# Reordering the start of a two-layer trunk: ada_w beside half of x, two channel blocks per quarter

## The chip, the cores and the metric

The kernel runs on all 8 cores of one Trainium2 chip. Each core computes one of the 8 sequences of the batch and shares nothing with the others but the weights it reads. The metric is the device time in microseconds of the slowest core.

## The reference

Input is x (8 sequences of 2048 tokens, 1024 channels, float32) and one condition vector c per sequence. Two layers follow, each of the form x + gate(c) * Mixer(RMSNorm(x) * (1 + scale(c)) + shift(c)). The change touches the first layer only:

```
shift, scale, gate = split(silu(c) @ ada_w + ada_b, 3)
h = rms_norm(x, g) * (1 + scale) + shift
val, glu_gate, z = split(h @ w_in, 3)             # 1024 -> 3 x 1024
u = val * sigmoid(glu_gate)
u = causal depthwise convolution of u over tokens, 31 taps, + bias
u = silu(layer_norm(u))
x = x + gate * ((u * silu(z)) @ w_out)
```

The second layer is dilated sliding-window attention with three head groups; it makes up two thirds of the time and is untouched.

## The kernel before, in words

Everything is written out by hand: five programs, one per engine, ordered by semaphores. DMA goes through two queues: SyncE's hardware queue (x, the convolution's intermediate products, biases, the output), and GpSimd's software queue, which also casts from float32 to bf16 (all weights). The DMAs of a queue are issued in program order.

x stays in SBUF as 16 tiles of 128 tokens x 1024 channels (512 KB each). Four tiles form a quarter of 512 tokens.

**The start.** SyncE issues the 16 tiles of x one behind the other (line 359). GpSimd issues the first block's weights and taps, then for each quarter does its share of the normalisation (`norm_scale`, line 1307) and behind each of the first two quarters issues four of the eight 512 KB parts of ada_w (`load_ada`, line 1328) that give shift and scale. Per quarter ScalarE squares the four tiles and takes the root (`norm_stats`, line 761; lines 751 and 758), VectorE takes the reciprocal and scales two tiles (`norm_rstd`, line 936), GpSimd the two others (line 1316), into one of two buffers xn0. TensorE transposes them in 8 groups of 4 (`transposes`, line 442; line 461), through PSUM banks 4 to 7, and VectorE copies each group to hT (line 989). When all four quarters are through, TensorE computes shift and scale with 128 matmuls of two columns (`modulation`, line 414), and hT is multiplied and shifted in place by `hT_scale`: six of a quarter's eight 128-channel parts by VectorE (line 996), two by ScalarE (line 790). The first quarter is scaled before the projection loop, the others in its first three steps.

**The projection loop.** Step n of 32 projects one channel block of 128 (value and gate, 16 matmuls, `ag_tile`, lines 473 and 485) for one quarter. Block cc and quarter r are n // 4 and n % 4. ScalarE takes the sigmoid of the gate half (line 803), VectorE the product into one of four buffers ub (line 1036), SyncE writes that to DRAM (line 365) and, when a block is complete, reads it back with tokens reordered (line 382, at the steps in READ_AT, 4 cc + 5). A convolution tile (12 small matmuls, `conv_tile`, lines 489 and 502) runs CONV_LAG = 9 steps behind its projection, on Toeplitz matrices that VectorE (line 1018) and GpSimd (line 1351) build from the taps. VectorE adds the bias (line 1045). In steps 32 to 40, TensorE projects z tiles (`z_tile`, line 533) beside the last convolution tiles; then come the remaining z tiles, the layer norm's diagonal matmuls (line 522) and the output projection.

**Weights.** There are two slots wsl for the blocks' weights. GpSimd loads block cc + 2 into the slot of block cc when that has been projected (`load_w`, lines 1331 and 1334), ahead of its odd tap matrix of block cc; in blocks 4 and 5 a part of ada_w for the gate (line 1304) is loaded behind the tap matrix; then the taps of block cc + 2 and one block's z weights (line 1373).

## Time and profile before

| | us |
|---|---|
| three runs, median (lowest to highest) | 1194.72 (1193.24 to 1195.62) |
| profiled execution, time | 1194.52 |
| its span on the slowest core (core 5) | 1192.8 |
| spans of the eight cores | 1177.6 to 1192.8 |
| TensorE busy | 1101.9 (92%) |
| VectorE busy | 838.4 (70%) |
| ScalarE busy | 742.9 (62%) |
| GpSimd busy | 260.3 (22%) |

The profile is of one execution. A span runs from the first to the last instruction of a core; the execution's time has 1.7 us around it. PE is TensorE, PEld its weight loads, DVE VectorE, ACT ScalarE, POOL GpSimd, SP SyncE; a q behind a name is the engine's sequencer or DMA queue. In a row of the timeline stand the start, the duration, the engine, the line of the kernel, the operation, what it writes and reads, and how many instructions are merged in the row; in brackets stands the idle time before it and what ended this. In the chain of waits stand the start, the duration and what the chain ran through.

### The profile page before, as it was taken

How to read it: one execution, taken by the hardware profiler on the slowest of the kernel's cores; microseconds unless marked ns; L12 is line 12 of the kernel's file. 1: busy time of each engine (PE TensorE's matmuls, PEld its weight loads, DVE VectorE, ACT ScalarE, POOL GpSimd, SP SyncE). 2: the span in 40 equal slices, each digit the busy share in tenths (PEclk: the TensorE clock that was granted, in tenths of full speed). 3: DMA queues.
4: the chain of work that ended last, by engine and by line, in shares of the span. 5: the costliest groups of instructions: out<-in, count | busy, mean ns of one | idle time of the engine just before them, and what ended most of it. 6: DMA issues, size and time to landing. Idle time of an engine off the chain costs nothing.

```text
span 1192.8 us, 29010 instructions; the slowest of 8 cores (1177.6 to 1192.8 us)
## 1 busy us (share of the span) xinstructions
PE 1101.9 (92%) x9633; PEld 673.7 (56%) x9633; DVE 838.4 (70%) x1386; ACT 742.9 (62%) x1600; POOL 260.3 (22%) x291
## 2 busy tenths in 40 slices
PE   1289998999998999999999999999999999999898
PEld 1244554556554566656666656567566566666543
DVE  2444777954896658867867768867867867876686
ACT  4321111244664588888887887887887887887810
POOL 2303344310233312212112112212111211111100
PEclk9779999999999999999999999999999999999799
DMA  9927687285304503213213113211221130320533
GB/s 227 212 51 140 115 143 139 41 141 84 60 1 76 102 10 59 39 27 59 37 28 59 37 28 54 42 28 30 45 48 28 37 59 12 54 42 5 161 124 159
DMA packets 66238, 84.86 MB, mean 71 GB/s; under 512 B 37296, under 2 KB 42032, under 8 KB 66096
## 3 DMA queue, kind: packets, MB, share of 16 engines
q0 software_dynamic: 22032, 48.87, 25.9%
q1 hardware_dynamic: 44064, 34.14, 9.9%
q8 instruction: 84, 1.38, 0.5%
q14 instruction: 58, 0.48, 0.1%
HBM read 115.60 MB, written 16.25 MB: 111 GB/s over the span
## 4 chain that ended last, share of the span: by engine, by line
PE 80%; DMA 7%; ACT 3%; issue 3%; DVE 3%; SPq 1%; POOL 1%; DVEq 0%; ACTq 0%; POOLq 0%
PE bank L630 36%; PE bank L617 8%; PE bank L485 8%; PE bank L665 6%; PE bank L699 4%; PE bank L691 3%; DMA xs<-x 3%; PE bank L546 3%; PE bank L682 2%; PE bank L533 2%; DMA arena<-ada_w 2%; PE bank L583 2%; SPq L359 1%; DMA conv_in<-arena 1%; PE bank L502 1%
## 5 line engine op out<-in xcount | busy, mean ns | idle before, releaser
L630 PE MATMUL bank<-hT,arena 128*128 128x512 bf16 x2048 | 484.2, 380 | 0.5 <-ACT arena L847 0.5
L630 PEld LDWEIGHTS bank<-hT,arena 128*128 128x128 bf16 x2048 | 192.9, 98 | 187.3 <-issue 2.5
L895 ACT ACTIVATE arena<-bank,arena 128x256 bf16<-128x256 f32 (+1 forms) x768 | 276.1, 423 | 18.7 <-PE bank L665 17.4
L1176 DVE SCALAR_TENSOR_TENSOR arena<-bank,gq,arena 128x512 bf16<-128x512 f32 x192 | 208.5, 1128 | 84.9 <-ACT arena L850 84.1
L1418 POOL TENSOR_TENSOR arena<-arena 128x512 bf16<-128x512 bf16 x96 | 99.6, 1039 | 491.5 <-DVE arena L1200 491.5
L485 PE MATMUL bank<-hT,arena 128*128 128x512 bf16 x512 | 118.7, 389 | 7.2 <-ACT hT L790 4.7
L617 PE MATMUL bank<-arena,hT 128*128 128x128 bf16 x2048 | 124.7, 219 | 0.0
L665 PE MATMUL bank<-arena 128*128 128x256 bf16 (+1 forms) x768 | 119.6, 251 | 4.2 <-ACT arena L895 3.7
L617 PEld LDWEIGHTS bank<-arena,hT 128*128 128x128 bf16 x2048 | 119.9, 106 | 3.0 <-issue 1.9
L1228 DVE TENSOR_TENSOR arena<-arena 128x512 bf16<-128x512 bf16 x176 | 83.6, 475 | 51.4 <-ACT arena L895 50.3
L847 ACT ACTIVATE arena<-bank,epsb 128x512 f32<-128x512 f32 x96 | 66.0, 687 | 79.2 <-PE bank L583 78.4
L665 PEld LDWEIGHTS bank<-arena 128*128 128x128 bf16 x768 | 64.6, 98 | 54.9 <-issue 6.8
L485 PEld LDWEIGHTS bank<-hT,arena 128*128 128x128 bf16 x512 | 50.0, 100 | 66.1 <-issue 13.8
L803 ACT ACTIVATE arena<-bank 128x512 f32<-128x512 f32 x32 | 19.1, 597 | 106.9 <-PE bank L485 96.3
L870 ACT ACTIVATE arena<-bank 128x512 bf16<-128x512 f32 x96 | 57.3, 597 | 24.2 <-PE bank L630 22.7
L691 PE MATMUL bank<-arena 128*128 128x128 bf16 (+1 forms) x512 | 71.3, 242 | 0.1
L1200 DVE CAST arena<-bank 128x512 bf16<-128x512 f32 x96 | 66.0, 687 | 0.0
L850 ACT ACTIVATE arena<-arena 128x512 f32<-128x512 f32 x96 | 60.4, 629 | 8.8
L1376 POOL DMA_DIRECT2D arena<-w x80 | 43.7, 549 | 85.8 <-PE bank L630 64.5
L546 PE MATMUL bank<-arena 128*128 128x512 bf16 x256 | 59.8, 379 | 1.3 <-DVE arena L1128 1.3
L461 PE MATMUL bank<-cstb,arena 128*128 128x128 bf16 x128 | 14.1, 310 | 50.3 <-POOL arena L1316 50.3
L533 PE MATMUL bank<-hT,arena 128*128 128x512 bf16 x256 | 59.2, 379 | 1.3 <-DVE arena L1036 1.3
(119 smaller groups left out, 1530.3 us busy)
## 6 DMA issues: line engine op xcount, KB each, us to landing
arena<-w POOLq DMA_DIRECT2D x80, 256.0 KB, 5.1
arena<-ada_w POOLq DMA_DIRECT2D x24, 512.0 KB, 8.5
xs<-x SPq DMA_DIRECT2D x16, 512.0 KB, 19.2
y<-xs SPq DMA_DIRECT2D x16, 512.0 KB, 2.6
arena<-w POOLq DMA_DIRECT2D x8, 512.0 KB, 9.8
conv_in<-arena SPq DMA_DIRECT2D x32, 128.0 KB, 5.7
arena<-conv_in SPq DMA_DIRECT2D x8, 512.0 KB, 6.1
arena<-wo POOLq DMA_DIRECT2D x16, 256.0 KB, 6.1
```

The costliest lines, as they stand in the source:

```text
L485: mm = e.matmul(banks[b][:, :], lhsT=wsl[cc % 2][:, dc, 128 * half:128 * half + 128], rhs=hT[:, dc, r * 512:(r + 1) * 512], start=(dc == 0 ...
L533: mm = e.matmul(banks[n % 4][:, :], lhsT=zsl0[cc][:, dc, :], rhs=hT[:, dc, t4 * 512:(t4 + 1) * 512], start=(dc == 0), stop=(dc == 7))
L546: mm = e.matmul(banks[pb][:, :], lhsT=gt(t4, kc)[:, tt % 4 * 128:tt % 4 * 128 + 128], rhs=wo0s[:, kc, (n % 2) * 512:(n % 2 + 1) * 512], st ...
L617: mm = e.matmul(banks[b][:, blk * 128:(blk + 1) * 128], lhsT=hT[:, dc, 512 * r + first:512 * r + last:by], rhs=w[:, dc, :], start=(dc == 0 ...
L630: mm = e.matmul(banks[b][:, :], lhsT=w[:, dc, :], rhs=hT[:, dc, r * 512:(r + 1) * 512], start=(dc == 0), stop=(dc == 7))
L665: mm = e.matmul(out, lhsT=keys[:, o:o + 128], rhs=queries, start=True, stop=True)
L691: mm = e.matmul(out, lhsT=Vt[g][:, kb, 64 * h:64 * h + 128], rhs=p_, start=False, stop=False, skip_group_check=True)
L847: e.activation(out=sdt[:, :], in_=banks[NORM_BANK[it]][:, :], func=AF.Ln, scale=1.0 / 64, bias=epsb[:, 0:1]).then_inc(sem["ln_q"], 1)
L895: x = e.activation(out=dst[:, off:off + ncol], in_=banks[4 + a % 2][:, off:off + ncol], func=AF.Exp, scale=rk)
L1176: a = e.scalar_tensor_tensor(out=dst.rearrange("p (j i) -> p j i", j=4), in0=banks[ITEM_BANK[it]][:, :].rearrange("p (i j) -> p j i", j=4) ...
L1228: e.tensor_tensor(out=pt, in0=pt, in1=em[:, None, :].broadcast_to([128, 2, 256]), op=ALU.mult).then_inc(sem["pmask"], 1)
L1418: e.tensor_tensor(out=dst, in0=src, in1=src, op=ALU.mult).then_inc(sem["ksq"], 1)
```

## The change

- The eight parts of ada_w are issued first on GpSimd's queue, ahead of the first block's weights. SyncE issues tiles 0 to 7 of x at the start as before, and tiles 8 to 15 only when all of ada_w has landed.
- Only quarters 0 and 1 go through norm, transposes and scaling before the projection loop. Modulation follows them.
- The order of the first eight projections is new (`AG_ORDER`): (block 0, quarter 0), (1, 0), (0, 1), (1, 1), (0, 2), (1, 2), (0, 3), (1, 3). The rest is as before.
- ScalarE's squares and root of quarters 2 and 3 stand behind the sigmoids of steps 1 and 2, VectorE's reciprocal and scaling behind the products of the same steps. TensorE transposes quarter 2 behind projection 3, quarter 3 behind projection 5. For these two quarters the scale and shift are applied straight from PSUM, with no copy to hT before, behind the sigmoid and the product of steps 3 and 5. ScalarE's two parts are now 3 and 7 instead of 0 and 4.
- There is a third slot for weights, which block 2 uses; it lies in the last part of ada_w's buffers (loaded behind the modulation) and in the place of the last two z weights. In GpSimd's program a weight load now stands behind the odd tap matrix of its step; blocks 3 and 4 wait for projection 7, block 5 for 15, block 6 for 19, block 7 for 23.
- The convolution runs 10 steps behind. The first two blocks are read back in steps 7 and 9, the others in 4 cc + 5 as before. VectorE's tap matrices come one step later.

```diff
-CONV_LAG = 9
-READ_AT = {4 * _cc + 5: _cc for _cc in range(8)}
+CONV_LAG = 10
+AG_ORDER = [(n % 2, n // 2) if n < 8 else divmod(n, 4) for n in range(32)]
+READ_AT = {7: 0, 9: 1}
+READ_AT.update({4 * _cc + 5: _cc for _cc in range(2, 8)})
+W_SLOT = (0, 1, 2, 1, 0, 1, 0, 1)
+W_COUNT = [W_SLOT[:cc + 1].count(W_SLOT[cc]) for cc in range(8)]
...
+    wsl.append(ar.tb[:, (mark0 - 4096) // 2:mark0 // 2].rearrange("p (c n) -> p c n", c=8))
...
         for tt in range(NT):
+            if tt == 8:
+                e.wait_ge(ada_in[1], 64)
             e.dma_start(out=xs[:, tt, :], in_=x_c[rem(tt)]).then_inc(xy_moved[tt], 16)
...
-                for k in range(4):
-                    e.wait_ge(u_moved[k], 16 * (cb + 1))
+                for k in (cb, cb + 2) if cb < 2 else range(4):
+                    e.wait_ge(u_moved[k], 16 * max(cb + 1, 2))
...
+                elif l == 0 and c in (3, 7):
+                    take(pb, "hT_act", 2 * tg + c // 4 + 1)
+                elif l == 0:
+                    take(pb, "hT_dve", 6 * tg + c - c // 4 + 1)
...
-        for tg in range(4):
-            transposes(0, tg, xn0[tg % 2])
+        for tg in range(2):
+            transposes(0, tg, xn0[tg])
         for part in range(2):
             modulation(part)
...
             if n < 32:
                 ag_tile(n)
+                if n in (3, 5):
+                    transposes(0, (n + 1) // 2, xn0[(n + 1) // 2 % 2])
...
         hT_scale(0)
+        hT_scale(1)
         e.wait_ge(sem["vecs_in"], 16)
         for n in range(32):
-            if n < 3:
-                hT_scale(n + 1)
             e.wait_ge(sem["ag_mm"], n + 1)
             if n >= 2:
                 e.wait_ge(sem["u"], n - 1)
             e.activation(out=sig[n % 2][:, :], in_=banks[2 + n % 2][:, :], func=AF.Sigmoid).then_inc(sem["sig"], 1)
+            if n in (1, 2):
+                norm_stats(n + 1, xn0[(n + 1) % 2])
+            if n in (3, 5):
+                hT_scale((n + 1) // 2)
...
+            if n in (1, 2):
+                norm_rstd(0, n + 1, xn0[(n + 1) % 2])
+            if n in (3, 5):
+                hT_scale((n + 1) // 2)
...
-            k, part = divmod(n - 5, 4)
-            if n >= 5 and k < 8 and part < 2:
+            k, part = divmod(n - 6, 4)
+            if n >= 6 and k < 8 and part < 2:
                 tap_matrix(2 * k, part)
...
+        for tg in range(2):
+            load_ada(tg)
         load_w(0)
+        load_w(1)
         load_taps(0)
-        for tg in range(4):
+        for tg in range(2):
+            norm_scale(0, tg, xn0[tg])
+        load_w(2)
+        load_taps(1)
+        for tg in range(2, 4):
             norm_scale(0, tg, xn0[tg % 2])
-            if tg < 2:
-                load_ada(tg)
-        load_w(1)
-        load_taps(1)
         for cc in range(8):
-            if cc + 2 < 8:
-                load_w(cc + 2)
             tap_matrix(2 * cc + 1)
+            if cc == 0:
+                load_w(3)
+                load_w(4)
+            elif cc < 4:
+                load_w(cc + 4)
```

## Rows read from the trace of the kernel before

**Rows 1.** Head of the page.
```profile
span 1192.8 us, 29010 instructions; the slowest of 8 cores (1177.6 to 1192.8 us)
```
**Rows 2.** Chain of waits, core 5, 0 to 110 us (start, duration, what).
```profile
18.15 37.05 DMA xs<-x
...
64.41 3.40 PE bank L414 x128
...
70.80 9.71 PE bank L485 x32
...
82.15 27.79 PE bank L485 x128
```
**Rows 3.** Timeline, core 5: ScalarE's squares of tiles 3, 13 and 16 of x.
```profile
17.25 1.06 ACT L751 ACTIVATE arena<-xs 128x1024 bf16<-128x1024 f32 x1 [4.15 <-DMA xs<-x]
...
41.04 1.06 ACT L751 ACTIVATE arena<-xs 128x1024 bf16<-128x1024 f32 x1 [3.84 <-DMA xs<-x]
...
55.28 1.06 ACT L751 ACTIVATE arena<-xs 128x1024 bf16<-128x1024 f32 x1 [3.25 <-DMA xs<-x]
```
**Rows 4.** DMA queues, core 5, 0 to 64 us (packets, MB, share of 16 engines).
```profile
q0 software_dynamic: 1622, 5.17, 51.1%
q1 hardware_dynamic: 2592, 8.44, 44.6%
```
**Rows 5.** Issues of ada_w, line 1328, core 5.
```profile
L1328 POOL DMA_DIRECT2D arena<-ada_w x8: 535/558/581, 26.1 to 35.6; - x8
...
DMA to landing us min/median/max: 11.3/21.9/28.3
```
**Rows 6.** Timeline, core 5, TensorE around projection 28.
```profile
167.69 0.83 PE L502 MATMUL bank<-arena 128*128 128x128 bf16 x12
...
187.52 5.30 PE L485 MATMUL bank<-hT,arena 128*128 128x512 bf16 x16 [2.50 <-DMA arena<-w]
192.65 0.83 PE L502 MATMUL bank<-arena 128*128 128x128 bf16 x12
...
198.08 0.83 PE L502 MATMUL bank<-arena 128*128 128x128 bf16 x12 [1.14 <-DMA arena<-conv_in]
```
**Rows 7.** Timeline, core 5: a norm, and the first projections.
```profile
19.52 1.06 ACT L751 ACTIVATE arena<-xs 128x1024 bf16<-128x1024 f32 x1 [1.11 <-DMA xs<-x]
...
22.09 0.30 ACT L758 ACTIVATE ss<-ss,epsb 128x4 f32<-128x4 f32 x1
...
26.46 3.57 PE L461 MATMUL bank<-cstb,arena 128*128 128x128 bf16 x32 [26.46 <-POOL arena L1316]
...
27.16 3.41 DVE L989 COPY hT<-bank 128x512 bf16<-128x512 bf16 x8 [2.03 <-PE bank L461]
...
77.13 1.28 ACT L803 ACT_TABLE_LOAD   x1 [5.71 <-PE bank L485]
78.42 0.60 ACT L803 ACTIVATE arena<-bank 128x512 f32<-128x512 f32 x1
...
79.12 0.69 DVE L1036 TENSOR_TENSOR arena<-bank,arena 128x512 bf16<-128x512 f32 x1 [6.63 <-ACT arena L803]
79.73 2.02 DVE L996 TENSOR_SCALAR hT<-hT,modA,modT 128x512 bf16<-128x512 bf16 x6
```
**Rows 8.** Timeline, core 5, GpSimd ahead of the last block's weight.
```profile
164.55 5.30 POOL L1351 TENSOR_TENSOR arena<-arena,cstb 128x3072 bf16<-128x3072 bf16 x1 [7.37 <-PE bank L502]
...
173.29 0.53 POOL L1334 DMA_DIRECT2D arena<-w  x1 [0.20 <-issue]
```
**Rows 9.** Landings, core 5, of the reads (line 382), then the writes (365), 78 to 200 us.
```profile
DMA to landing us min/median/max: 4.4/6.9/10.6
...
DMA to landing us min/median/max: 2.0/5.7/14.9
```
**Rows 10.** Line 522 on core 3, then core 5 (durations ns, first and last start us).
```profile
L522 PE MATMUL bank<-arena x128: 216/219/219, 242.3 to 329.4; 128*128 128x128 bf16 x128
...
L522 PE MATMUL bank<-arena x128: 216/219/219, 252.6 to 340.3; 128*128 128x128 bf16 x128
```

More of the change, by code:

```diff
@@ L197, in build @@
     later_in = [nc.alloc_semaphore(f"later_in{i}") for i in range(2)]
-    w0s_in = [nc.alloc_semaphore(f"w0s_in{i}") for i in range(2)]
+    w0s_in = [nc.alloc_semaphore(f"w0s_in{i}") for i in range(3)]
     w0z_in = [nc.alloc_semaphore(f"w0z_in{i}") for i in range(8)]
@@ L484, in ag_tile @@
                 for dc in range(8):
-                    mm = e.matmul(banks[b][:, :], lhsT=wsl[cc % 2][:, dc, 128 * half:128 * half + 128],
+                    mm = e.matmul(banks[b][:, :], lhsT=wsl[W_SLOT[cc]][:, dc, 128 * half:128 * half + 128],
                                   rhs=hT[:, dc, r * 512:(r + 1) * 512], start=(dc == 0), stop=(dc == 7))
@@ L786, in hT_scale @@
                 e.wait_ge(sem["modA"], 1)
-            for c in (0, 4):
+            for c in (3, 7):
                 dst = hT[:, c, tg * 512:(tg + 1) * 512]
-                e.wait_ge(sem["hT_raw"], 8 * tg + c + 1)
-                e.activation(out=dst, in_=dst, func=AF.Identity,
+                if tg < 2:
+                    e.wait_ge(sem["hT_raw"], 8 * tg + c + 1)
+                else:
+                    e.wait_ge(sem["hT_tr"], 8 * tg + c + 1)
+                e.activation(out=dst, in_=dst if tg < 2 else bankb[4 + c % 4][:, 0:512], func=AF.Identity,
                              scale=modA[:, 0, c:c + 1], bias=modT[:, 0, c:c + 1]).then_inc(sem["hT_act"], 1)
         hT_scale(0)
+        hT_scale(1)
         e.wait_ge(sem["vecs_in"], 16)
         for n in range(32):
-            if n < 3:
-                hT_scale(n + 1)
             e.wait_ge(sem["ag_mm"], n + 1)
@@ L992, in hT_scale @@
         def hT_scale(tg):
-            for c in (1, 2, 3, 5, 6, 7):
+            for c in (0, 1, 2, 4, 5, 6):
                 dst = hT[:, c, tg * 512:(tg + 1) * 512]
-                e.wait_ge(sem["hT_raw"], 8 * tg + c + 1)
-                e.tensor_scalar(out=dst, in0=dst, scalar1=modA[:, 0, c:c + 1], scalar2=modT[:, 0, c:c + 1],
+                if tg < 2:
+                    e.wait_ge(sem["hT_raw"], 8 * tg + c + 1)
+                else:
+                    e.wait_ge(sem["hT_tr"], 8 * tg + c + 1)
+                e.tensor_scalar(out=dst, in0=dst if tg < 2 else bankb[4 + c % 4][:, 0:512], scalar1=modA[:, 0, c:c + 1], scalar2=modT[:, 0, c:c + 1],
                                 op0=ALU.mult, op1=ALU.add).then_inc(sem["hT_dve"], 1)
-        for tg in range(4):
-            norm_rstd(0, tg, xn0[tg % 2])
+        for tg in range(2):
+            norm_rstd(0, tg, xn0[tg])
             hT_evict(tg)
@@ L1028, in dve_program @@
         for n in range(32 + CONV_LAG):
-            if n < 3:
-                hT_scale(n + 1)
             if n < 32:
-                cc, r = divmod(n, 4)
+                k = n % 4
                 e.wait_ge(sem["sig"], n + 1)
-                if cc > 0:
-                    e.wait_ge(u_moved[r], 16 * cc)
-                e.tensor_tensor(out=ub[:, 4 * r:4 * r + 4, :].rearrange("p q i -> p (q i)"), in0=banks[n % 2][:, :],
+                if n >= 4:
+                    e.wait_ge(u_moved[k], 16 * (n // 4))
+                e.tensor_tensor(out=ub[:, 4 * k:4 * k + 4, :].rearrange("p q i -> p (q i)"), in0=banks[n % 2][:, :],
                                 in1=sig[n % 2][:, :], op=ALU.mult).then_inc(sem["u"], 1)
+            if n in (1, 2):
+                norm_rstd(0, n + 1, xn0[(n + 1) % 2])
+            if n in (3, 5):
+                hT_scale((n + 1) // 2)
             m = n - CONV_LAG
@@ L1331, in load_w @@
         def load_w(cc):
-            if cc >= 2:
-                e.wait_ge(sem["ag_mm"], 4 * (cc - 1))
-            e.dma_start(out=wsl[cc % 2][:, :, :], in_=w0_d[cc].rearrange("p (c n) -> p c n", c=8)).then_inc(w0s_in[cc % 2], 16)
+            if cc == 2:
+                e.wait_ge(sem["mod_mm"], 2)
+            elif cc >= 3:
+                e.wait_ge(sem["ag_mm"], 4 * max(cc - 1, 2) if cc != 4 else 8)
+            e.dma_start(out=wsl[W_SLOT[cc]][:, :, :], in_=w0_d[cc].rearrange("p (c n) -> p c n", c=8)
+                        ).then_inc(w0s_in[W_SLOT[cc]], 16)
         def load_taps(cc):
@@ L1353, in tap_matrix @@
                             in1=pick[:, None, :].broadcast_to([128, 384, 8]), op=ALU.mult).then_inc(sem["taps_pool"], 1)
+        for tg in range(2):
+            load_ada(tg)
         load_w(0)
+        load_w(1)
         load_taps(0)
-        for tg in range(4):
+        for tg in range(2):
+            norm_scale(0, tg, xn0[tg])
+        load_w(2)
+        load_taps(1)
+        for tg in range(2, 4):
             norm_scale(0, tg, xn0[tg % 2])
-            if tg < 2:
-                load_ada(tg)
-        load_w(1)
-        load_taps(1)
         for cc in range(8):
-            if cc + 2 < 8:
-                load_w(cc + 2)
             tap_matrix(2 * cc + 1)
+            if cc == 0:
[3 more added lines that the diff above has]
+                load_w(cc + 4)
             if cc in (4, 5):
```

15 lines of the change are left out of this document (8 added, 7 removed).

## The prediction

> **What bounds the kernel now.** I read the page's head first, then the chain of waits of the first 110 us, then the timeline, then who waited for whom in the middle. The slowest core is core 5 with 1192.8 us, the fastest core 3 with 1177.6 [rows 1, 10], and I follow core 5. Its execution took 1194.52 us, 1.7 more than the span and 0.2 below the median of the three runs (1194.72), so a difference in the span is a difference in the time. TensorE is busy for 92% of the span, so what can be had is the idle time of TensorE: nearly 70 us at the start, and short holes later.
>
> The start hangs on DMA. The chain waits for the last of the 16 tiles of x until 55.2, then runs through GpSimd's part of the normalised tile, 32 transposes, the 128 small matmuls of the modulation and the scaling to the first projection at 70.80 [rows 2]. From the last tile to the first projection it is 70.80 - 55.28 = 15.5 us. ada_w's last part took 28.3 us from its issue at 35.6, so it landed at 63.9, just ahead of the modulation at 64.41 [rows 2, 5]: bringing x forward alone would help little.
>
> In the middle, core 5 has a hole that core 3 doesn't have. Projection 28 starts at 187.52 after 2.50 us of waiting for a weight, takes 192.65 - 187.52 = 5.13 us where one of those at full clock takes 27.79 / 8 = 3.47, and a convolution tile then waits 1.14 us for its input [rows 2, 6]. Together 2.5 + 1.7 + 1.1 = 5.3 us.
>
> **The start after the change: transfers.** The bytes up to the end of the start are the same. New is that x's first eight tiles (4.19 MB) run beside all eight parts of ada_w (4.19 MB), and x's other eight wait for these. Up to 64 us the software queue moved 5.17 MB in 51.1% of the engines' time and the hardware queue 8.44 MB in 44.6% [rows 4], that is 158 and 296 GB/s if alone. So ada_w costs 26.5 us and half of x 14.2, in sum 40.7, begun at about 3: ada_w done near 44 to 48. Where both ran before, one tile of x came every (55.28 - 41.04) / 3 = 4.8 us [rows 3]. Before, the first three tiles were there by 17.25 with the block weight and the taps beside them; I keep that, and give the remaining five 4.8 us each: the eighth tile at 41.5, ada_w at about 47.5, which the modulation (at T0 - 6.4 = 50.6) finds ready. With the same 15.5 us behind it the first projection starts at T0 = 57.0, 13.8 us earlier than before. Bounds for the eighth tile: 36 (the software queue starts late, as ada_w's first part landed 11.3 us after its issue [rows 5]) to 45 (all eight at 4.8 and a slow start). The block weights, behind ada_w in GpSimd's queue, share with x's next tiles at that pace and land near 53 and 58, ahead of T0 and T0 + 6.3. Tile 12 of x comes at 62 to 67, tile 16 by 70.
>
> The moved issues cost no path. GpSimd sends eight parts of ada_w, two weights and taps at 0.53 each [rows 8] by 9 us, and its first part of a norm has the fourth tile of x to wait for. Behind SyncE's new wait for ada_w stand x's second half (counted above) and the stores of the products, which begin after T0. Behind GpSimd's new wait for the modulation stand the third weight, taps and its norms for quarters 3 and 4, all wanted later than T0 + 16.
>
> **The start after the change: what is now in the projections' way.** Before, quarters 3 and 4 were transposed under the transfers. Now their norms stand in the projection loop. I count from T0, with before's durations [rows 2, 7].
> - Projection 0 takes 6.33 (70.80 to 77.13, at half clock), projection 1 ends at +9.7, projections 2 and 3 at 3.47 each (27.79 / 8) end at +16.7.
> - ScalarE starts the third quarter's squares behind the second sigmoid (0.60) at +10.3. Four squares to the end of the root took 3 x 1.06 + 2.87 (19.52 to 22.39) = 6.0, the last part with a table load of 1.28: +16.3. From the root to the first transpose it was 26.46 - 22.39 = 4.1: +20.4. TensorE has stood since +16.7.
> - Transposes 0 to 3 of the quarter fill the four banks. The rest wait for a scaled bank, and VectorE's scaling stands behind the product of projection 3. For that ScalarE needs a sigmoid with a new table (1.9), four squares and a root (6.0), and again a table and a sigmoid (1.9): +26.1; VectorE then product 0.7 and scale 0.4 to +27.5. Four more groups of transposes at 0.45 and ScalarE's last scale at 0.8 give +30.8 for projection 4. The hole from +16.7 to +30.8 is 14.1 us, 3.6 of it transposes.
> - Projections 4 and 5: 6.9, and clock. A hole of 1.6 us (80.5 to 82.15) left the clock at full, the one of 2.5 before projection 28 cost 5.13 - 3.47 = 1.7 [rows 2, 6]. I take that 1.7, nearest in kind; bounds 0 and 2.9 (projection 0: 6.33 against 3.47). End at +39.4.
> - The fourth quarter's norm is ready by then; left are sigmoid, product and scale (1.4 + 0.5), the second half of the transposes (1.8) and ScalarE's scale (0.9): projection 6 at +44.1, projection 8 at +51.0.
> The scale now reads PSUM, a form not in the trace; bounds per instruction are 0.34 (2.02 / 6, from SBUF) and 0.69 (product, from PSUM in f32). I take 0.43, the eight copies out of PSUM in 3.41 [rows 7]. Only two of them are exposed, 0.5 us at most.
>
> Projection 8 so starts at 57.0 + 51.0 = 108.0. Before it was 82.15 + 6 x 3.47 = 103.0 [rows 2]. The front loses 5.0 us: 13.8 of earlier start against 18.8 of new holes and moved transposes.
>
> The Trainium skill speaks against this interleaving (ScalarE: Activation LUTs, What ACT_TABLE_LOAD costs): it puts about 1.38 us of drain beside the load's 1.28 at each switch of table. The rows show the activation 0.01 us behind the load's end (77.13 + 1.28, 78.42) [rows 7]. By the page four switches in the chain would cost 5.5 us more.
>
> **First convolution.** The first block's input is complete only after projection 6, where before it was after 3. From the end of projection 6: product 1.4, write 2.0 in a quiet stretch, but SyncE stores projection 7's product first, so the read goes at about +5.0. The convolution tile behind projection 10 needs it at 4 x 3.45 = +13.8. The slack is 8.8; reads took 4.4 to 10.6 and such a write from 2.0 to 14.9 [rows 9], and this one shares with four loads that GpSimd sends when projection 7 ends (two weights, taps, z weights, some 1.5 MB). I take 10.3 and 1.5 us of stall; bounds 0 and 3.5 with the clock.
>
> **Middle.** The last weight was issued at 173.29, behind a 5.30 us tap matrix, a load of ada_w, taps and z weights [rows 8], and landed 14.2 us later. Projection 23 ended at 167.7 [rows 6], so it went 5.6 us late. After the change it is the first load behind projection 23's end, ahead of those three; GpSimd waits there, but its next tap matrix could not start earlier anyway. The 2.5 and the clock's 1.7 go. The 1.14 goes too, as the convolution is one projection (4.1 us) later against its reads. -5.3, bounds 0 and -5.5. The tap matrices of VectorE and GpSimd both move by one projection, so that they meet as before. Taps are now asked for behind a weight, two to three projections (8 to 12 us) before VectorE wants them, against 4.4 to 10.6 for a read of the other queue; I take nothing, and 1 us if that cover goes. At the end one z tile (half a projection, 1.7 us) fewer lies between the last convolution and the layer norm's first use; bounds 0 and 1.7, and I take nothing, as VectorE, not TensorE, ends that stretch and the extra tile fills TensorE's waits there.
>
> **Sum.** +5.0 + 1.5 - 5.3 = +1.2 on 1194.5: 1195.7, say 1196. Core 3 without a hole in the middle would gain nothing there and get +6.5, still under core 5. Its transposes of the layer norm start at 242.3 against 252.6 [rows 10], a distance that must shrink.
>
> **Rivals.**
> - Front loss and middle gain cancel, as above: 1196, within 0.2% (1192.3 to 1197.1), which is about what a measurement can tell from no change. 0.34; its own range is that band.
> - The hole in the middle stays: GpSimd sends its loads in a burst behind projection 23, and if the last weight still takes over 16.5 us (four projections of 4.1) to land, or the stores behind it 14.9, the 5.3 stay. For it speaks that cores differ in it, so it is contention; against it the weight's place in the queue. 1201. 0.26.
> - x is favoured in the sharing and the eighth tile lands by 36. Then ada_w decides, at 47.5, and the modulation's second half with what follows (70.80 - 64.41 - 1.7 = 4.7 us) gives T0 = 52.2: 1191. For it speaks that the software queue is slow to start (11.3 us to its first landing), against it the four tiles at 4.8. 0.23.
> - The third quarter isn't there when ScalarE wants it (T0 + 10.3 = 67): SyncE asks for it only at 47.5, and the second group of weights may push tile 12 to 70. Everything behind shifts by 3: 1199. 0.07.
> - The table switches cost more than the load: 1201. 0.02.
> - Less is exposed at projection 4 (full clock, no stall at the first convolution): 1192. 0.08.
>
> Faster by over 0.2%: 0.23 + 0.08 = 0.31; same 0.34; slower 0.26 + 0.07 + 0.02 = 0.35. The range takes in both main rivals and the bounds of the eighth tile and clock: 1187 to 1204.
>
> **What would show it.** Step by step on core 5: the eighth tile's square at 41 to 42 and the first projection near 57; between projections 3 and 4 about 14 us of which 3.6 are transposes; projection 8 near 108; the convolution's first tile waiting 0 to 3 us on its input; no wait for a weight in the middle. It is wrong if the first projection is before 53 or after 61, if the hole before projection 4 is under 9 us, or if the slowest core is one that had no hole before.

## The result, and the profile after

The changed kernel took 1219.97 us (median of four executions, 1212.87 to 1227.61), the kernel before in the same session 1193.98 (four, 1192.11 to 1195.62): a ratio of 1.0222, 95% interval 1.0174 to 1.0271. The change makes the kernel slower, where the forecast was 1196 us and no difference, in a range of 1187 to 1204.

The first line of the page of the changed kernel, which answers to [rows 1]:

```profile
span 1225.9 us, 28979 instructions; the slowest of 8 cores (1198.0 to 1225.9 us)
```

The span and the mean granted clock of each core in the same execution:

```profile
core 0: 1204.2 us, clock 0.983
core 1: 1198.0 us, clock 0.977
core 2: 1210.3 us, clock 0.980
core 3: 1204.3 us, clock 0.984
core 4: 1204.8 us, clock 0.973
core 5: 1209.0 us, clock 0.982
core 6: 1225.9 us, clock 0.960
core 7: 1222.5 us, clock 0.949
```

In two of the four executions (1226.82 and 1227.61, the profiled one among them) cores 6 and 7 ran at a lower clock for part of the time, for a reason that is not known (no execution of the kernel before shows two cores alone at such a clock, so the change itself may bring it on), and what the change costs without this is read from cores 0 to 5 and from the other two (1212.87 and 1213.12) against 1194: about 19 us, a ratio of 1.016.

This is TensorE on core 5 of the changed kernel, in the timeline (start, duration, what, and in brackets the idle time before it and what ended it). Line 496 is the projection, 472 the transposes, 513 the convolution, 544 the z tiles, 445 the modulation of the later layers:

```profile
55.01 16.16 PE L496 MATMUL bank<-hT,arena 128*128 128x512 bf16 x64 [3.08 <-ACT hT L806]
74.85 1.05 PE L472 MATMUL bank<-cstb,arena 128*128 128x128 bf16 x16 [3.67 <-POOL arena L1341]
82.37 1.91 PE L472 MATMUL bank<-cstb,arena 128*128 128x128 bf16 x16 [6.47 <-DVE hT L1018]
85.62 9.31 PE L496 MATMUL bank<-hT,arena 128*128 128x512 bf16 x32 [1.34 <-ACT hT L806]
...
99.98 12.21 PE L496 MATMUL bank<-hT,arena 128*128 128x512 bf16 x48 [1.34 <-ACT hT L806]
...
125.95 1.44 PE L513 MATMUL bank<-arena 128*128 128x128 bf16 x12 [6.86 <-DMA arena<-conv_in]
127.19 5.58 PE L496 MATMUL bank<-hT,arena 128*128 128x512 bf16 x16
...
133.27 3.62 PE L496 MATMUL bank<-hT,arena 128*128 128x512 bf16 x16
...
159.29 3.61 PE L496 MATMUL bank<-hT,arena 128*128 128x512 bf16 x16 [1.11 <-DVE arena L1057]
...
219.54 1.89 PE L544 MATMUL bank<-hT,arena 128*128 128x512 bf16 x8
...
239.54 0.83 PE L513 MATMUL bank<-arena 128*128 128x128 bf16 x12 [2.27 <-DVE arena L1070]
241.69 3.57 PE L544 MATMUL bank<-hT,arena 128*128 128x512 bf16 x8 [1.32 <-DMA arena<-w0z]
...
276.33 1.03 PE L445 MATMUL bank<-arena 128*128 128x256 bf16 x8 [3.14 <-DMA arena<-ada_w]
```

The first projection starts at 55.01, 15.8 us earlier than before [rows 2], and the hole between projections 3 and 4 (from 55.01 + 16.16 = 71.17 to 85.62) is there as forecast. The loss of the front is then followed by three things that the forecast had small or not at all: 6.86 us of waiting for the first convolution's input, with a slow projection behind it (5.58 against 3.62); three waits of 1.1 us for VectorE in the middle, of which the one at 159.29 is shown; and in the z stage a longer wait for VectorE (2.27) and one for a z weight, with a slow tile behind them (3.57 against 1.89). Behind the z stage, TensorE waits 3.14 for a part of ada_w of the later layers, where before it waited 0.39. The waits for the last weight and the convolution's input in the middle [rows 6] are gone.

Set side by side by milestones, us against before (core 5 had the hole in the middle before, core 3 had none):

| stretch | forecast (core 5) | core 5 | core 3 |
|---|---|---|---|
| to the first projection | -13.8 | -15.8 (70.8 to 55.0) | -11.1 (67.0 to 55.9) |
| from there to projection 8 | +18.8 | +21.5 | +20.8 |
| first convolution tile, wait and clock | +1.5 | +8.9 | +7.2 |
| rest of the projections | -5.3 | -2.0 | +3.3 |
| z tiles, to the first turned tile | 0 | +5.5 (45.6 to 51.1) | +3.6 (45.6 to 49.2) |
| turned tiles, to the first projection of attention | 0 | +2.7 | +0.7 |
| rest | 0 | -4.5 | +1.9 |
| span | +1.2 | +16.2 | +26.7 |

Projection 8 stands at about 108.7 on core 5 and 108.0 on core 3, counted from projection 6 (99.98 and 101.06) in steps of 3.47, with 1.8 of slow clock on core 5. The parts add to within 0.5 us. What the last row is made of was not followed.

Some 9 us of core 5's column is slow matmuls behind the waits: 2.2 in projections 4 and 5 (9.15 to the next transpose instead of 6.94), 1.8 in projections 6 to 8, 2.5 behind the first convolution's wait and 2.7 in the z stage. The forecast had 1.7 in projections 4 and 5, and took away the 1.7 of projection 28.

Both columns compare single executions. Which core ends last changes from one to the next: core 5, the slowest of the profiled execution of the kernel before with 1192.8, ended between 1178.3 and 1194.4 in others.

### The profile page after: what moved, and what is told of

Its sections match the earlier page's. It is cut to its first block, busy times and chain, and to the rows that moved or that the text cites. A ratio compares the mean times of both kernels' runs of the same rounds, so it can differ in the third digit from the quotient of the medians.

```text
span 1225.9 us, 28979 instructions; the slowest of 8 cores (1198.0 to 1225.9 us)
## 1 busy us (share of the span) xinstructions
PE 1128.9 (92%) x9633; PEld 681.8 (56%) x9633; DVE 838.1 (68%) x1370; ACT 747.5 (61%) x1604; POOL 260.5 (21%) x291
## 3 DMA queue, kind: packets, MB, share of 16 engines
q8 instruction: 84, 1.38, 0.5%
## 4 chain that ended last, share of the span: by engine, by line
PE 82%; DMA 7%; ACT 4%; issue 3%; DVE 2%; POOL 1%; SPq 1%; DVEq 0%; ACTq 0%; POOLq 0%
PE bank L643 34%; PE bank L496 9%; PE bank L630 8%; PE bank L678 5%; PE bank L544 5%; PE bank L712 4%; PE bank L704 3%; PE bank L557 3%; DMA xs<-x 3%; PE bank L695 2%; PE bank L513 2%; PE bank L596 2%; DMA arena<-ada_w 1%; DMA arena<-conv_in 1%; DMA hT<-uT_keep 1%
## 5 line engine op out<-in xcount | busy, mean ns | idle before, releaser
L643 PE MATMUL bank<-hT,arena 128*128 128x512 bf16 x2048 | 483.2, 379 | 0.5 <-ACT arena L866 0.5
L643 PEld LDWEIGHTS bank<-hT,arena 128*128 128x128 bf16 x2048 | 192.6, 98 | 186.5 <-issue 1.2
L496 PE MATMUL bank<-hT,arena 128*128 128x512 bf16 x512 | 135.2, 428 | 5.8 <-ACT hT L806 5.8
L496 PEld LDWEIGHTS bank<-hT,arena 128*128 128x128 bf16 x512 | 53.8, 107 | 75.3 <-issue 55.7
L678 PEld LDWEIGHTS bank<-arena 128*128 128x128 bf16 x768 | 64.7, 98 | 54.7 <-issue 6.5
L544 PE MATMUL bank<-hT,arena 128*128 128x512 bf16 x256 | 68.0, 419 | 1.6 <-DMA arena<-w0z 1.6
L1057 DVE TENSOR_TENSOR arena<-bank,arena 128x512 bf16<-128x512 f32 x32 | 22.0, 688 | 66.1 <-ACT arena L818 66.1
```

Of the source, the lines that this page charges most:

```text
L496: mm = e.matmul(banks[b][:, :], lhsT=wsl[W_SLOT[cc]][:, dc, 128 * half:128 * half + 128], rhs=hT[:, dc, r * 512:(r + 1) * 512], start=(dc ...
L544: mm = e.matmul(banks[n % 4][:, :], lhsT=zsl0[cc][:, dc, :], rhs=hT[:, dc, t4 * 512:(t4 + 1) * 512], start=(dc == 0), stop=(dc == 7))
L643: mm = e.matmul(banks[b][:, :], lhsT=w[:, dc, :], rhs=hT[:, dc, r * 512:(r + 1) * 512], start=(dc == 0), stop=(dc == 7))
L678: mm = e.matmul(out, lhsT=keys[:, o:o + 128], rhs=queries, start=True, stop=True)
```

## The experiments

The theory after the comparison: the loss is a sum of several terms, none of which is the whole. These are the half-empty front (the hole at T0 + 16.7), GpSimd's burst of two weights at projection 8, the order of GpSimd's issues in the middle, and the last z weight. The rival is that one cause, the lag of ten projections or a shared clock effect, carries most of it. Each ratio below is against before's executions of the same session, whose median was 1195.88 for the first four, 1195.27 for the next four and 1192.99 for the last three.

**Block 4's weight later.** It is asked for behind projection 10 instead of in one burst with block 3's.

```diff
             if cc == 0:
                 load_w(3)
-                load_w(4)
...
+            if cc == 0:
+                e.wait_ge(sem["ag_mm"], 11)
+                load_w(4)
```

> The changed kernel with one load moved: block 4's weight is asked for behind projection 10 instead of together with block 3's behind projection 7. Theory: the first read of the convolution's input (14.6 us to landing on core 5) is slow because GpSimd puts two weights, taps and z weights (1.5 MB) on the DMA engines 1.7 us before it. With one weight less it lands in 9 to 11 us, and the first convolution tile waits 1 to 3 us instead of 6.9; time 4 to 6 us less than the changed kernel's 1213 in its quick runs, so about 1208. Rival: the read is slow because of the write of projection 7's product in front of it in SyncE's queue and its own small packets; then landing and wait stay within 1.5 us of 14.6 and 6.9, and the time stays at 1213. Second rival: it stays slow because one weight is enough to fill the engines; landing 12 to 14, wait 4 to 6.

Measured: 1208.93, 1.0111 (1.0084 to 1.0138), where the change has 1.016. The landing of the first read (line 389) and of the two weights (line 1361) in the changed kernel on core 5, then of the first read in this one:

```profile
DMA to landing us min/median/max: 14.6/14.6/14.6
...
DMA to landing us min/median/max: 7.3/8.9/10.5
```

```profile
DMA to landing us min/median/max: 11.2/11.2/11.2
```

The read lands 3.4 us sooner on core 5; on core 3 it takes 6.7 instead of 12.8, and TensorE doesn't wait for it there. Core 3 is the exception: on the seven other cores the read takes 10.6 to 13.2 us (12.0 to 14.7 with the burst), and TensorE waits 2.8 to 5.4. So the second weight is a part of what delays the read, 0.8 to 6.1 us of it from core to core. Cores 0, 4 and 7 (12.1 to 13.2, waits of 4.4 to 5.4) lie where the second rival had them, which says that one weight is enough to keep the read slow. Some 5 us of the time hang on it.

**Last z weight early**, asked for with the one before.

```diff
-            e.dma_start(out=zsl0[cc][:, :, :], in_=w0z_d[cc]...).then_inc(w0z_in[cc], 16)
+            for zc in {6: (6, 7), 7: ()}.get(cc, (cc,)):
+                e.dma_start(out=zsl0[zc][:, :, :], in_=w0z_d[zc]...).then_inc(w0z_in[zc], 16)
```

> The changed kernel with the last block's z weights asked for together with the one before, one tap matrix earlier. Theory: the wait of 0.7 to 1.6 us for z weights at about 240, seen on every core looked at, and the half clock behind it (3.3 to 3.6 us for a z tile instead of 1.9) come only from GpSimd's last tap matrix, which moved one projection later with the longer lag while the z tiles did not. Expected: no wait for z weights, z tile 7 at 1.9, 3 us less time (about 1210 for 1213). Rival: VectorE sets the end of that stretch anyway (its tap matrix of 5.65 and the wait of 2.3 on it); then TensorE gains 3 us at the z tile and gives 2 or more back before the layer norm's first matmuls, and the time moves by under 1 us.

Measured: 1211.81, 1.0131 (1.0096 to 1.0165). The wait for the z weight is gone, and the z stage of core 5 falls from 51.1 to 48.6 us. The slow tile that was to go with it stays; TensorE on core 5, behind the wait for VectorE alone:

```profile
237.90 0.84 PE L513 MATMUL bank<-arena 128*128 128x128 bf16 x12 [2.27 <-DVE arena L1070]
238.57 3.58 PE L544 MATMUL bank<-hT,arena 128*128 128x512 bf16 x8
```

In the kernel before, the same place on core 5 has the shorter wait, and the z tile behind it takes 1.89:

```profile
223.99 0.83 PE L502 MATMUL bank<-arena 128*128 128x128 bf16 x12 [1.67 <-DVE arena L1045]
```

So the slow tile doesn't need the z weight's wait; on six of the eight cores the matmuls behind the 2.27 are slow here, on two (1 and 6) they aren't. The interval touches the change's 1.016, so the gain in time is at most shown as small.

**Weights last, tap matrix first.** Taps and z weights are issued before GpSimd waits for the weight's slot, so that its tap matrix starts one issue behind that wait and not three.

```diff
             if cc == 0:
                 load_w(3)
                 load_w(4)
-            elif cc < 4:
-                load_w(cc + 4)
...
             e.dma_start(out=zsl0[cc][:, :, :], ...
+            if 1 <= cc < 4:
+                load_w(cc + 4)
```

> The changed kernel with GpSimd's order altered for blocks 1 to 3: taps and z weights are issued ahead of the wait for the free weight slot, so that only the weight (0.6 us) lies between that wait and the next tap matrix, not three issues (1.65 us). Theory: the three waits of 1.1 us on VectorE's product (projections 18, 22 and 26) come from GpSimd's tap matrix starting 1.65 us later against VectorE's; VectorE's tap matrix then takes 7.0 instead of 5.6. Expected: these waits fall to 0 to 0.1 each, VectorE's tap matrix back at 5.6 to 6.0, 3 us less time (1210 for 1213). Rival: they come from the longer lag itself (one more convolution tile's addition in front of the product); then all three stay at 1.1.

Measured: 1209.89, 1.0124 (1.0096 to 1.0152); the three waits for VectorE's product are gone on cores 3 and 5, and VectorE's half tap matrix beside GpSimd's takes 5.91. What they were is seen in the changed kernel on core 5, GpSimd first, then VectorE:

```profile
149.80 0.60 POOL L1361 DMA_DIRECT2D arena<-w  x1 [10.91 <-PE bank L496]
150.39 0.55 POOL L1368 DMA_DIRECT2D arena<-taps  x1
150.91 0.56 POOL L1407 DMA_DIRECT2D arena<-w0z  x1
151.45 5.35 POOL L1379 TENSOR_TENSOR arena<-arena,cstb 128x3072 bf16<-128x3072 bf16 x1
```

```profile
147.26 1.75 DVE L1041 TENSOR_TENSOR arena<-arena,cstb 128x1536 bf16<-128x1536 bf16 x1
...
151.39 7.04 DVE L1041 TENSOR_TENSOR arena<-arena,cstb 128x1536 bf16<-128x1536 bf16 x1
158.35 0.68 DVE L1057 TENSOR_TENSOR arena<-bank,arena 128x512 bf16<-128x512 f32 x1
```

VectorE's half tap matrix takes 1.75 us alone and 7.04 beside GpSimd's, and ends 1.6 us behind GpSimd's end (151.45 + 5.35 = 156.80, 151.39 + 7.04 = 158.43). Before, GpSimd had begun 1.3 us ahead of it, and the same instruction took 5.61. GpSimd, then VectorE, on core 3 of the kernel before:

```profile
143.38 5.30 POOL L1351 TENSOR_TENSOR arena<-arena,cstb 128x3072 bf16<-128x3072 bf16 x1 [7.37 <-PE bank L502]
```

```profile
144.68 5.61 DVE L1018 TENSOR_TENSOR arena<-arena,cstb 128x1536 bf16<-128x1536 bf16 x1
```

The product that frees the bank stands behind it. The Trainium skill (SBUF — State Buffer, Terms) says that the two engines arbitrate for one port pair that is held for the full instruction and that the loser blocks; the trace agrees with the blocking, as VectorE's end follows GpSimd's by 1.6 us in both. The loser is VectorE in both, in the changed kernel although its row starts 0.06 us ahead of GpSimd's.

**Norms of quarters 3 and 4 earlier.** ScalarE's squares of three tiles stand ahead of the first sigmoid, the fourth and the root behind the second, and the fourth quarter's are spread over two projections.

```diff
+        e.wait_ge(sem["hT_tr"], 8)
+        for j in range(3):
+            norm_square(0, 8 + j, xn0[0][:, j, :])
...
-            if n in (1, 2):
-                norm_stats(n + 1, xn0[(n + 1) % 2])
+            if n == 1:
+                norm_square(0, 11, xn0[0][:, 3, :])
+                norm_root(0, 2)
+            if n == 2:
+                e.wait_ge(sem["hT_tr"], 16)
+                norm_square(0, 12, xn0[1][:, 0, :])
+                norm_square(0, 13, xn0[1][:, 1, :])
...
```

> The changed kernel with ScalarE's squares of the third quarter ahead of the first sigmoid (the last one behind the second), those of the fourth spread behind sigmoids 2 and 3, and VectorE's part of the fourth quarter's norm behind projection 3's product. Theory: the 14 us between projections 3 and 4 are a chain on ScalarE that the order of its program makes, not one of transfers: tiles 9 to 11 of x have landed by 57.4, tile 12 by 62.8. Expected: projection 4 at 75 to 78 instead of 85.6 on core 5, no half clock in it, projection 8 near 96 to 98 instead of 108.8; time 10 to 12 us less than 1213. Rival: x's second half sets the pace; with it the hole shrinks by under 4 us. Rival 2: what is gained in front is given back at the first convolution tile, whose wait grows by the same amount because its input's path (taps, bias, read) is tied to DMA; then projection 8 is early and projection 12 is not.

Measured: 1205.43, 1.0082 (1.0057 to 1.0106), the largest gain of one edit. TensorE on core 5:

```profile
57.09 15.76 PE L496 MATMUL bank<-hT,arena 128*128 128x512 bf16 x64 [3.08 <-ACT hT L806]
73.35 1.05 PE L472 MATMUL bank<-cstb,arena 128*128 128x128 bf16 x16 [0.51 <-POOL arena L1357]
...
78.22 8.53 PE L496 MATMUL bank<-hT,arena 128*128 128x512 bf16 x32 [1.34 <-ACT hT L806]
```

Projection 4 starts at T0 + 21.1 instead of T0 + 30.6 (T0 is the start of the first projection), so 9.5 us of the hole were ScalarE's order of work. The wait of the first convolution tile stays (6.7). The time falls by 8 to 9 us (1213 to 1205.4, 1.016 to 1.0082), less than the 10 to 12 expected: projections 4 and 5 still have slow matmuls (8.53 where two take 6.94), which were to go.

**Before, with the lag alone.** Only the convolution's lag and VectorE's tap matrices are moved by one projection.

```diff
-CONV_LAG = 9
+CONV_LAG = 10
...
-            k, part = divmod(n - 5, 4)
-            if n >= 5 and k < 8 and part < 2:
+            k, part = divmod(n - 6, 4)
+            if n >= 6 and k < 8 and part < 2:
```

> The kernel before with only the longer lag: convolution and VectorE's even tap matrices one projection later, weights, norms and ada_w as they were. Theory: the changed kernel lost its hole in the middle (2.5 us for the last weight, half clock behind it, 1.1 for the convolution's input) through the weight's place in GpSimd's queue, not through the lag, while the wait for z weights at the end came with the lag. Expected: the wait for the last weight stays on the cores that had it (0.6 to 2.7), the wait for the convolution's input goes, a wait for z weights of 0 to 1.5 us appears near z tile 7, no waits of 1.1 on the product; time 1193 to 1199, as before within 0.3%. Rival: the lag by itself costs (z weights with half clock, one z tile fewer behind the convolutions): 1199 to 1203. Rival 2: the lag removes the whole hole: 1188 to 1191.

Measured: 1208.43, 1.0110 (1.0093 to 1.0127), 13 us slower than before. No theory had this. TensorE on core 3, then GpSimd:

```profile
138.66 6.42 PE L485 MATMUL bank<-hT,arena 128*128 128x512 bf16 x16 [3.43 <-DMA arena<-w]
...
181.69 5.40 PE L485 MATMUL bank<-hT,arena 128*128 128x512 bf16 x16 [7.07 <-DMA arena<-w]
```

```profile
158.28 5.30 POOL L1351 TENSOR_TENSOR arena<-arena,cstb 128x3072 bf16<-128x3072 bf16 x1 [13.78 <-PE bank L502]
165.74 0.60 POOL L1340 DMA_DIRECT2D arena<-taps  x1 [2.16 <-DVE arena L1018]
166.33 0.55 POOL L1373 DMA_DIRECT2D arena<-w0z  x1
166.85 0.56 POOL L1334 DMA_DIRECT2D arena<-w  x1
```

In before, GpSimd asks for a weight (166.85) behind a tap matrix that waits for the convolution, for 13.78 us here. A convolution that is one projection later makes the weights behind it about one projection later, and two of them miss on this core (two or three on each core): 10.5 us of waits and 4.6 of clock behind them (6.42 and 5.40 against 3.62). The change itself asks for weights ahead of the tap matrix, so that this damage doesn't occur in it, and this run doesn't say what the lag costs inside the change. Only its z stage can be carried over: it takes 47.8 to 50.7 us on the eight cores, where it took 45.6, with VectorE's wait at 2.27 and 0.2 to 1.0 for the z weight, as in the changed kernel. It does say that a step which the forecast priced at nothing hangs on the order of another engine's loads.

**All four edits together.**

> The four edits together on the changed kernel: norms of the third and fourth quarter earlier, block 4's weight later, taps and z weights ahead of the wait for a weight, last z weights one step earlier. Theory: they are separate places on one path and add up: from 1213 or so 8 (norms: 1205.4 measured), 4 (weight), 2 to 3 (order), 0 to 1 (z weights) come off: 1197 to 1200, the kernel before again. Rival: they overlap, as the early block reaches the first convolution tile sooner and waits there for the same read: 1201 to 1204.

Measured: 1195.36, 1.0006 (0.9995 to 1.0016). The four single gains against 1.016 add to 0.5 + 0.3 + 0.4 + 0.8 = 2.0%, which would give 0.996; the combination wins back 1.5%. The terms are nearly a sum, and with all four mended the early start only pays for its own cost. On core 5 TensorE now waits for no transfer between 60 and 280 us, but on the seven other cores it still waits 1.4 to 4.8 for the first convolution tile, as the rival had it. The largest single term, the norms, is half of the loss.

**The same, with the first reads a step sooner.**

```diff
-READ_AT = {7: 0, 9: 1}
+READ_AT = {6: 0, 8: 1}
```

> The same four edits, and the first two blocks are read back in steps 6 and 8 instead of 7 and 9, so that the first read goes out ahead of GpSimd's burst behind projection 7 and not behind projection 7's product. Theory: the read then lands in 4 to 7 us, the first convolution tile never waits (3.4 us of wait on core 5 with the later weight alone) and the clock isn't lost there: 1193 to 1197, 3 to 5 less than with the four edits alone. Rival: SyncE, which waits for the last write's landing before the read, now holds back projection 7's product and the product buffers; then a wait on products appears and the time is as with the four edits.

Measured: 1192.84, 0.9976 (0.9965 to 0.9987), faster than before by 2 to 4 us and the fastest kernel of the study. TensorE's waits on core 5 from 60 to 280 us (what waited for what, total, times, longest):

```profile
PE bank L513 <- DVE arena L1086: 3.6, 2, 2.3
PE bank L496 <- ACT hT L806: 2.7, 2, 1.3
PE bank L472 <- DVE hT L1032: 2.3, 2, 1.3
PE bank L472 <- POOL arena L1357: 0.5, 1, 0.5
```

No wait for a transfer is left on this core. On cores 1, 2 and 6 the first read is in time too (7.5 to 8.0 us to landing on these four); on cores 0, 3, 4 and 7 it takes 10.0 to 13.6, and TensorE waits 3.8, 0.3, 2.9 and 1.3. With the second weight out of the burst, a read that is sent a step sooner is there in time on half of the cores.

**The change, with the reads a step sooner and nothing else.**

> The changed kernel with only the reads of the first two blocks in steps 6 and 8 instead of 7 and 9. Theory: it is the burst (two weights, taps, z weights) that makes the read slow; sent about 1.5 us earlier, ahead of the burst, it lands in 5 to 9 us instead of 12.8 to 14.6, and the wait of 5 to 6.9 us at the first convolution tile falls to 0 to 2: time 1206 to 1209 where the changed kernel has 1213. Rival: a read still on its way when the burst comes is slowed all the same (landing 11 or more), wait 3 to 5, time 1210 to 1212.

Measured: 1214.36, 1.0161 (1.0143 to 1.0179): nothing gained. The read now goes out 0.3 us ahead of the burst (107.63 against 107.94 on core 5) and ahead of projection 7's product, and still lands 14.5 us after its issue (14.5 to 16.5 on the eight cores); TensorE waits 4.7 on core 5, 6.5 on core 3. So the write of projection 7's product, the rival of the first experiment, isn't what makes it slow, and 0.3 us of lead on the burst don't help.

**All four edits and the early reads, with a lag of 9.** The kernel of 0.9976 with the lag put back.

```diff
-CONV_LAG = 10
+CONV_LAG = 9
...
-            k, part = divmod(n - 6, 4)
-            if n >= 6 and k < 8 and part < 2:
+            k, part = divmod(n - 5, 4)
+            if n >= 5 and k < 8 and part < 2:
```

> The combination with the four edits and the reads at steps 6 and 8 (1192.84, 0.998 of before), with the convolution's lag back at 9 projections and VectorE's tap matrices a step earlier; all else as it was. Theory (the lag of 10 alone costs time at the end of the projections and in the z stage: it made before 13 us slower, and in the combination the stretch from the first z tile to the first turned tile is 47.1 to 48.6 us, in before 45.6): that stretch falls to about 45.6 to 46.5 and the time to 1188 to 1191. First rival (the lag cost only in before's own order of GpSimd's loads, where a weight stands behind a tap matrix; here it costs nothing): 1191.5 to 1194, the stretch unchanged. Second rival (the first read is then needed a projection sooner and comes late again): a wait of 2 to 4 us before the first convolution tile on several cores, 1193 to 1197.

Measured: about 1196, 1.0027 (1.0015 to 1.0039). The stretch of z tiles fell to 45.6 and 45.7 us, as the theory had it, but the first convolution tile waits 5.5 us (core 3) and 6.3 (core 5), 4.4 to 6.2 on the others: the second rival, above its size of 2 to 4, takes more than the z stage gives. The read isn't only needed a projection sooner, it also takes longer, 10.7 to 12.6 us on the eight cores: with the earlier tap matrices GpSimd sends taps and z weights right behind the weight (98.93, 99.53 and 100.05 on core 5), where with the lag of 10 they followed it by 3.3 us (99.85, then 103.13). From block 2 on VectorE's half tap matrices take 1.75 each, beside no work of GpSimd's.

**The change with a lag of 9 and early reads.**

> The changed kernel with the reads at steps 6 and 8 (1214.36) and the convolution's lag at 9, VectorE's tap matrices a step earlier. It is the change with before's lag, so it tells what the lag carries of the change's loss. Theory (the lag is a part of the loss, the bursts and the hole the rest): z stage 1.5 to 3 us shorter, the waits for VectorE's product at projections 18, 22, 26 at most 0.5 us each instead of 1.1, but the wait of the first convolution tile up to 3.6 us longer, as read 0 lands when it did: 1207 to 1212. Rival (the lag carries nothing; the wait for read 0 only gets longer): 1213 to 1218.

Measured: 1208.80, 1.0130 (1.0108 to 1.0151), against 1.0161 for the same with a lag of 10. TensorE's waits on core 3 from 60 to 275 us:

```profile
PE bank L472 <- DVE hT L1018: 7.8, 2, 6.5
PE bank L513 <- DMA arena<-conv_in: 10.4, 1, 10.4
...
PE bank L544 <- DVE arena L1057: 1.3, 1, 1.3
```

The waits for the product at projections 18, 22 and 26 and that for the z weight are gone, and the z stage is at 45.6: VectorE's wait is at 1.67 again, and no z tile is slow. The wait of the first convolution tile is 10.4 instead of 6.5: the same landing, met a projection sooner. The lag so carries about 0.3% of the change's 1.6%, all of it behind projection 16, while it covers 3.9 us of the late read on core 3.

**The same combination with lag 9, later modulation.** The modulation parts stand behind z tiles 14 and 16 instead of 12 and 14.

```diff
-LATER_A = {n: k for k, n in enumerate((12, 14))}
+LATER_A = {n: k for k, n in enumerate((14, 16))}
```

> As the first kernel of this call (combination with lag 9), and TensorE's two modulation parts of the later layers put behind z tiles 14 and 16 instead of 12 and 14, because the trace of the combination shows TensorE waiting 1.5 to 3.5 us there for the weights' transfer. Theory: that wait (1.5 to 3.5 us) goes, and the time is 1 to 3 us under the first kernel of this call. Rival (VectorE's work for the turn tiles is queued behind these two parts, so that the first turned tile waits instead): same time or up to 2 us more, with the wait before the turned tile longer by what went.

Measured: 1.0063 (1.0033 to 1.0093), not faster. The wait that it was to remove was already down to 0.3 and 0.4 us in the kernel that it is compared with, and came out at 2.2 and 1.0 here. It settles nothing on its rival.

## Why the prediction was wrong

**The steps that held.** On core 5, T0 was 55.0 (forecast 57.0), the eighth tile's square 39.6 (41 to 42), the hole before projection 4 14.5 us (14.1), projection 4 at T0 + 30.6 (30.8), projection 6 at T0 + 45.0 (44.1), projection 8 at 108.7 (108.0). The scaling from PSUM took 2.82 / 6 = 0.47 (0.43). The last weight is no longer waited for, as said. A part of the agreement is luck: from T0 + 26.1 the forecast's own terms (0.7 and 0.4, then 1.8 and 0.8) add to T0 + 29.8 and not to 30.8, and the slow matmuls in projections 6 to 8 (1.8) were not in it. Table loads cost what their row says; ScalarE on core 5:

```profile
69.18 1.28 ACT L771 ACT_TABLE_LOAD   x1
70.48 0.30 ACT L771 ACTIVATE ss<-ss,epsb 128x4 f32<-128x4 f32 x1
70.79 1.28 ACT L818 ACT_TABLE_LOAD   x1
72.09 0.60 ACT L818 ACTIVATE arena<-bank 128x512 f32<-128x512 f32 x1
```

The next activation starts 0.01 to 0.02 us behind each load. The drain of 1.38 us that the Trainium skill (ScalarE: Activation LUTs, What ACT_TABLE_LOAD costs) puts beside each switch would have moved projection 4 to T0 + 36.3; it is at T0 + 30.6, so no part of it shows.

**First convolution: the term was mis-sized.** The forecast took a read of 10.3 us (near the end of the range in [rows 9], 10.6) and 1.5 of stall, with 3.5 at most. The read took 14.6 on core 5 and 12.8 on core 3, and 6.9 and 5.0 of stall came with about 2 of clock; +8.9 and +7.2 stand where the forecast has +1.5. The forecast named the burst beside the read and still bounded it by reads that had no such burst. The kernel with block 4's weight later showed the burst to be a part of it: the read then took 6.7 on core 3 and 10.6 to 13.2 on the others.

**Middle: "so that they meet as before" was wrong.** The hole of 5.3 us in the middle (5.2 to 6.7 on cores 1, 2 and 6, which had one too) went, as forecast. But GpSimd's tap matrix starts 1.4 us later against VectorE's, because GpSimd now sends three loads between its wait and its matrix; VectorE's takes 7.04 and TensorE waits 3 x 1.1. The kernel with weights last removed exactly these. So did the lag of 9, with which VectorE's halves are done before GpSimd's begins: the waits need both the order of the loads and the longer lag.

**The end of the lag: priced at nothing, worth 3.6 to 5.5.** The forecast looked at VectorE and the layer norm alone. What moves too is GpSimd's last tap matrix and with it the last z weight, which becomes late (1.32 on core 5, 0.71 on core 3), VectorE's wait (2.27 against 1.67), a slow tile behind these (3.57 and 3.26 against 1.89), and one more convolution tile of 0.67. The kernel with the last z weight early shows that the slow tile comes without the z weight's wait too. The pair of kernels with lags of 9 and 10 shows 45.6 against 48.8 to 49.3.

**The other cores: +6.5 was forecast for core 3, +26.7 measured.** The forecast followed the slowest core, the one that started latest (70.8) and had the hole. The changed kernel starts all cores at 54.7 to 56.0, so a core which began at 67.0 gains 4.7 us less, and pays for every new term with nothing in return in the middle. The sentence that core 3's distance of 10 us "must shrink" was right and was not put into the sum: 5.7 of front on core 5 are 9.7 on core 3. This miss did not set the time, though: core 3 ended at 1204.3, still under core 5 (1209.0) as forecast, and the slowest of cores 0 to 5 was core 2 (1210.3), which had the hole in the middle before. None of the marks set for being wrong was hit (the first projection, the hole, a slowest core that had none before): they watched the front, and more than half of the loss came behind it. The step that did show it was the first convolution tile, 6.86 us of waiting where 0 to 3 were expected.

**The rivals.** The eighth tile did not come by 36, and the hole in the middle did not stay, so neither main rival was what happened. The slower side had its 0.35 from the wrong mechanisms: no rival held a first read of over 14 us, or a z stage that grows. The read and the tap matrices were put at little or nothing with a sentence that named their cover, and in both the cover was another engine's or queue's timing that the change moves as well; the last z weight was not named at all.

**Open.** Why the first read still takes 10.6 to 13.2 us on seven cores and 6.7 on core 3 when the second weight is gone is not known; no run took away the first weight, the taps or the z weights beside it. Nor is it known why the same wait of 2.27 us leaves slow matmuls on some cores and none on others. That the lag costs 0.3% inside the change rests on one pair of kernels whose intervals overlap (to 1.0151, and from 1.0143), so the times alone don't settle its size; the z stage's 45.6 against 48.8 to 49.3 on cores 0, 3 and 5 is what shows it.

## What to carry over

A step moved by one slot moves what waits for it on every engine, and the loads queued behind that on GpSimd; here most of the price was not in the moved work but in the next transfer that stopped being early. A hole that only some cores have is a gain only for these, so work out the sum for a core without it as well. When a burst of loads is put beside a read that has little slack, take the price from rows that contain such a burst, or bound it well above all rows without one.

## What the runs showed of the hardware

- A clock between the levels. The stretch 125 to 285 us in the changed kernel, on core 5 and core 6 (length, busy time of each engine with counts, granted clock, share of the DMA engines, GB/s):

```profile
125.00:285.00 160.00, 147.69 (x992) 80.95 (x993) 119.10 (x157) 33.65 (x53) 53.75 (x36) 0.96 0.67 109
```

```profile
125.00:285.00 160.00, 157.32 (x895) 80.80 (x896) 116.32 (x150) 28.27 (x45) 52.08 (x34) 0.81 0.64 101
```

  On core 6 a projection takes 4.37 us instead of 3.62, evenly, with 434 to 438 ns a matmul. That is between the two levels (1.2 and 2.4 GHz) in all of the matmuls of the projections from 150 to 230 us, and not a mixture of instructions at one and at the other; the z tiles behind them have 423 to 438.
- A half tap matrix of VectorE is blocked for as long as GpSimd's is running, whether it started 1.3 us behind it or 0.06 ahead of it: 1.75 becomes 5.61 and 7.04, and VectorE ends 1.6 us behind GpSimd each time.
- Between 104 and 250 us, every wait of TensorE of 4.29 us or more was followed by slow matmuls (a whole projection took 4.3 to 6.0 instead of 3.62), none of up to 1.67 us that stood alone was, and those between went both ways: behind 2.50 and 3.43 us a projection took 5.30 and 6.42, behind 2.38, 3.45 and 3.60 it took 3.6; behind VectorE's 2.27 the z tile took 3.58 on core 5 of the kernel with the last z weight early and 1.89 on core 1. The forecast's 1.7 of clock for a hole of 14 us was near: projections 4 and 5 took 9.15 where two take 6.94.
